# Low halves of the weights: all 1024 columns of a unit on VectorE instead of 640 on VectorE and 384 on GpSimd

### What is the reference?

```python
h = rmsnorm(x, norm_mix_g)
z = h @ w_in                                  # 1024 x 7936: four mixers' inputs and four gates
a_u, a_v, b_b, b_c, b_x, c_q, c_k, c_v, d_z, gates = split(z)
y_a = gmlp_spatial_gate(a_u, a_v, ...) @ w_a_out
y_b = (b_b * causal_short_conv(b_c * b_x, b_conv)) @ w_b_out
y_c = dilated_mixture(c_q, c_k, c_v, rel_bias) @ w_c_out
y_d = multiscale_pool(d_z, d_w, d_scale) @ w_d_out
g = sigmoid(gates)
x = x + (g0 * y_a + g1 * y_b + g2 * y_c + g3 * y_d) @ w_o
h2 = rmsnorm(x, norm_ff_g)
x = x + square(relu(h2 @ w_ff1)) @ w_ff2      # width 4096 between
out = rmsnorm(x, final_g)
```

### Which lines change?

Columns 640 to 1023 of the low half go from POOL to DVE: DVE's instruction now covers all 1024 columns, and POOL has none. The two semaphores (`w_lo_dve`, `w_lo_pool`) become one (`w_lo_done`); SP and PE wait for it alone, and PE waits for the whole unit wherever it used to wait for its first columns. `SPLIT` is renamed `CUT`, with the same value, and only cuts the output.

```diff
-SPLIT = 640
+CUT = 640
...
-OUT_PARTS = (slice(0, SPLIT), slice(SPLIT, D))
+OUT_PARTS = (slice(0, CUT), slice(CUT, D))
...
@@ raw (SP)
                 elif u >= RAW_SLOTS + HEAD_UNITS:
-                    sp.wait_ge(w_lo_dve, u - RAW_SLOTS - HEAD_UNITS + 1)
-                    sp.wait_ge(w_lo_pool, u - RAW_SLOTS - HEAD_UNITS + 1)
+                    sp.wait_ge(w_lo_done, u - RAW_SLOTS - HEAD_UNITS + 1)
...
@@ gpsimd
-            def low(u):
-
-                pool.wait_ge(w_hi_done, u - HEAD_UNITS + 1)
-                raw, s, c = u % RAW_SLOTS, u % SLOTS, slice(SPLIT, UNIT)
-                pool.tensor_tensor(w_lo[:, s, c], w_raw[:, raw, c], w_hi[:, s, c].bitcast(F32), ALU.subtract).then_inc(w_lo_pool, 1)
-
-            def lows(first, last):
-                for u in range(first, last):
-                    low(u)
...
-            lows(HEAD_UNITS, SLOTS)
...
-            lows(SLOTS, U["V0", 0] + SLOTS + 1)
...
-            lows(U["V0", 0] + SLOTS + 1, U["D", 1] + SLOTS + 1)
...
             doubled(sums_of[4], sums_of[2], 2)
-            low(U["Bc", 0] + SLOTS)
-            low(U["Bc", 1] + SLOTS)
             doubled(sums_of[8], sums_of[4], 4)
...
-                lows(done, last)
-                done = last
                 pool.wait_ge(y_used, Y_ORDER.index((n, b)) + 1)
...
-            lows(done, N_UNITS)
...
@@ tensor
-            def weights(u, end=UNIT):
-                pe.wait_ge(w_lo_dve, u - HEAD_UNITS + 1)
-                if end > SPLIT:
-                    pe.wait_ge(w_lo_pool, u - HEAD_UNITS + 1)
+            def weights(u):
+                pe.wait_ge(w_lo_done, u - HEAD_UNITS + 1)
...
@@ vector
                     dve.wait_ge(w_hi_done, u - HEAD_UNITS + 1)
-                    raw, s, c = u % RAW_SLOTS, u % SLOTS, slice(0, SPLIT)
-                    dve.tensor_tensor(w_lo[:, s, c], w_raw[:, raw, c], w_hi[:, s, c].bitcast(F32), ALU.subtract).then_inc(w_lo_dve, 1)
+                    raw, s = u % RAW_SLOTS, u % SLOTS
+                    dve.tensor_tensor(w_lo[:, s, :], w_raw[:, raw, :], w_hi[:, s, :].bitcast(F32), ALU.subtract).then_inc(w_lo_done, 1)
```

More of the change, by code:

```diff
@@ L246, in build @@
         consts_set, dw_zero, ws_masked = sem("consts_set"), sem("dw_zero"), sem("ws_masked")
-        w_hi_done, w_lo_dve, w_lo_pool = sem("w_hi_done"), sem("w_lo_dve"), sem("w_lo_pool")
+        w_hi_done, w_lo_done = sem("w_hi_done"), sem("w_lo_done")
         x_first, h_first = sem("x_first"), sem("h_first")
@@ L409, in _ @@
             doubled(sums_of[4], sums_of[2], 2)
-            low(U["Bc", 0] + SLOTS)
-            low(U["Bc", 1] + SLOTS)
             doubled(sums_of[8], sums_of[4], 4)
             pool.tensor_tensor(sums_of[16][:, :, 8:], sums_of[8][:, :, 8:], sums_of[8][:, :, 0:NEAR - 8], ALU.add).then_inc(sums_set, 1)
-            low(U["Bx", 0] + SLOTS)
-            low(U["Bx", 1] + SLOTS)
             def tapped(back):
@@ L430, in _ @@
                                pattern=[[0, 4], [1, P]], channel_multiplier=-1).then_inc(ws_masked, 1)
-            done = U["Bx", 1] + SLOTS + 1
             adds = [(n, b) for n, b in Y_ORDER if b in (1, 2)]
             for i, (n, b) in enumerate(adds):
-                last = U[f"Y{n}_{b}", 0] + SLOTS - ((n, b) == (0, 2))
-                lows(done, last)
-                done = last
                 pool.wait_ge(y_used, Y_ORDER.index((n, b)) + 1)
@@ L521, in columns @@
                     u = U[work, k // 4]
-                    weights(u, (k % 4 + 1) * WIDTH)
+                    weights(u)
                     mm = by_acts(dst, u, slice(k % 4 * WIDTH, (k % 4 + 1) * WIDTH), lambda part_: feat[:, part_, k, toks], k == 0, k == KT - 1)
@@ L552, in own_columns @@
                         k = 2 * i + kk
-                        weights(U[name, i], (kk + 1) * HALF)
+                        weights(U[name, i])
                         mm = by_acts(dst, U[name, i], slice(kk * HALF, (kk + 1) * HALF), lambda part_: feat[:, part_, k, own], k == 0, k == KT - 1)
@@ L762, in branch_out @@
                 for k in range(2):
-                    weights(U[name, 0], (k + 1) * HALF)
+                    weights(U[name, 0])
                     mm = by_acts(dst, U[name, 0], slice(k * HALF, (k + 1) * HALF), lambda part_: branch[pos][:, part_, k, :], k == 0, k == 1)
@@ L859, in _ @@
                             k = 4 * i + 2 * ii + kk
-                            weights(u, (kk + 1) * HALF)
+                            weights(u)
                             mm = by_acts(hidden_bank[j], u, slice(kk * HALF, (kk + 1) * HALF), lambda part_: feat[:, part_, k, h2T_cols], k == 0, k == KT - 1)
@@ L876, in _ @@
                             width = FINAL[n][0].stop - FINAL[n][0].start
-                            weights(u, at + width)
+                            weights(u)
                             mm = by_acts(result[n][:, 0:width], u, slice(at, at + width),
```

### What does the profiler show before the change?

One profiled execution on the slowest core, in us unless ns is written; L12 is line 12 of the kernel. 1 busy time (PEld: TensorE's weight loads), 2 busy tenths in 40 slices (PEclk: granted clock), 3 DMA queues, 4 the chain that ended last, 5 costly groups with the idle time before them and its releaser, 6 DMA issues.

```text
span 389.5 us, 5563 instructions; the slowest of 8 cores (384.3 to 389.5 us)
## 1 busy us (share of the span) xinstructions
PE 351.9 (90%) x1918; PEld 301.1 (77%) x1918; DVE 292.7 (75%) x386; ACT 207.9 (53%) x277; POOL 226.5 (58%) x167
## 2 busy tenths in 40 slices
PE   1999998999999999888998968878799999998992
PEld 1999998999789998867787946556588877766882
DVE  1896049521863039799789989999878988999996
ACT  3991037211290066673663547655477875687571
POOL 0004024100384039694866457599789999999894
PEclk9999999999899999999998999999699999999998
DMA  6999303410345689778997533787989999899901
GB/s 188 308 297 291 118 20 98 157 54 2 114 105 133 137 225 313 259 254 257 250 329 252 166 117 131 260 296 237 300 272 317 303 336 314 299 318 320 358 34 55
DMA packets 26658, 83.66 MB, mean 215 GB/s; under 512 B 3431, under 2 KB 6759, under 8 KB 26632
## 3 DMA queue, kind: packets, MB, share of 16 engines
q1 hardware_dynamic: 26632, 83.31, 67.0%
HBM read 82.14 MB, written 1.16 MB: 214 GB/s over the span
## 4 chain that ended last, share of the span: by engine, by line
PE 49%; DVE 38%; issue 5%; ACT 5%; DMA 1%; SPq 0%; ACTq 0%; DVEq 0%
DVE w_lo L898 24%; PE banks L485 8%; PE banks L486 8%; PE banks L487 8%; PE banks L502 4%; PE banks L505 4%; PE banks L508 4%; ACT w_hi L1347 3%; PE banks L626 2%; PE banks L628 2%; PE banks L627 2%; DMA w_raw<-in_w 1%; PE banks L731 1%; DVE bias L1066 1%; DVE late L1215 1%
## 5 line engine op out<-in xcount | busy, mean ns | idle before, releaser
L377 POOL TENSOR_TENSOR w_lo<-w_raw,w_hi 128x384 fp32r<-128x384 f32 x140 | 207.5, 1511 | 128.9 <-ACT w_hi L1347 128.8
L898 DVE TENSOR_TENSOR w_lo<-w_raw,w_hi 128x640 fp32r<-128x640 f32 x140 | 181.8, 1335 | 60.5 <-ACT w_hi L1347 58.8
L1347 ACT ACTIVATE w_hi<-w_raw 128x1024 fp32r<-128x1024 f32 x140 | 140.9, 1052 | 55.9 <-PE banks L487 26.0
L485 PE MATMUL banks<-w_hi,features 128*128 128x512 f32 (+1 forms) x336 | 125.5, 374 | 10.5 <-DVE w_lo L898 8.4
L487 PE MATMUL banks<-w_hi,features 128*128 128x512 f32 (+1 forms) x336 | 120.3, 358 | 0.0
L486 PE MATMUL banks<-w_lo,features 128*128 128x512 f32 (+1 forms) x336 | 120.2, 358 | 0.0
L485 PEld LDWEIGHTS banks<-w_hi,features 128*128 128x128 f32 x336 | 68.7, 204 | 31.8 <-issue 16.3
L487 PEld LDWEIGHTS banks<-w_hi,features 128*128 128x128 f32 x336 | 68.8, 205 | 8.1
L486 PEld LDWEIGHTS banks<-w_lo,features 128*128 128x128 f32 x336 | 68.8, 205 | 5.5 <-issue 0.2
L502 PE MATMUL banks<-w_hi,features 128*128 128x256 f32 x64 | 17.8, 402 | 7.9 <-DVE w_hi L943 7.9
L502 PEld LDWEIGHTS banks<-w_hi,features 128*128 128x128 f32 x64 | 16.5, 330 | 7.9 <-DVE w_hi L943 7.9
(11 more groups left out here) (227 smaller groups left out, 440.4 us busy)
## 6 DMA issues: line engine op xcount, KB each, us to landing
w_raw<-in_w SPq DMA_DIRECT2D x140, 512.0 KB, 5.8
x_raw<-in_xT SPq DMA_DIRECT2D x7, 512.0 KB, 9.7
w_raw<-in_w SPq DMA_DIRECT2D x8, 128.0 KB, 8.3
dist_scratch<-dist_sb SPq DMA_DIRECT2D x3, 208.0 KB
x_raw<-in_xT SPq DMA_DIRECT2D x2, 256.0 KB, 4.3
bias<-dist_scratch SPq DMA_DIRECT2D x4, 128.0 KB, 3.9
bias<-dist_scratch SPq DMA_DIRECT2D x8, 64.0 KB, 4.4
tail<-in_x_own SPq DMA_DIRECT2D x1, 512.0 KB, 8.3
```

What stands on the lines that cost most here:

```text
L377: pool.tensor_tensor(w_lo[:, s, c], w_raw[:, raw, c], w_hi[:, s, c].bitcast(F32), ALU.subtract).then_inc(w_lo_pool, 1)
L485: pe.matmul(dst, act(0), w_hi[:, s, c], start=first, stop=False)
L898: dve.tensor_tensor(w_lo[:, s, c], w_raw[:, raw, c], w_hi[:, s, c].bitcast(F32), ALU.subtract).then_inc(w_lo_dve, 1)
L1347: act.activation(w_hi[:, s, :], w_raw[:, raw, :], ACT.Copy).then_inc(w_hi_done, 1)
```

### How long did it take before?

| | |
|---|---|
| time, median of 3 runs | 388.73 us (388.09 to 394.63) |
| span of the profiled execution, slowest core (3) | 389.5 us |
| spans of all cores in it | 384.3 to 389.5 us |
| its own time outside the span | not given |
| PE / DVE / ACT / POOL busy | 351.9 / 292.7 / 207.9 / 226.5 us (90 / 75 / 53 / 58%) |
| DMA | 83.66 MB, 215 GB/s over the span |
| L377, POOL, low half, x140 | 207.5 us busy, 1511 ns mean |
| L898, DVE, low half, x140 | 181.8 us busy, 1335 ns mean |
| L1347, ACT, high half, x140 | 140.9 us busy, 1052 ns mean |

### What happened to the run time?

The kernel now needs 5.5% less time.

The kernel after takes 375.26 us in the median of five runs (367.54 to 375.76), the kernel before 389.29 us beside it. In three of the five runs cores 0 and 1 were granted a PE clock of 0.91 to 0.92 where the other six had 0.99 or 1.00; without these the ratio is 0.9445, with a 95% interval of 0.9404 to 0.9486. That is 5.5% or 21.6 us less, where 17.1 us had been forecast. In the profiled execution the cores span 362.0 to 365.4 us; the rows after are of its slowest core, number 0, those before of core 3.

What follows compares the result with a forecast made beforehand. DVE, taking turns with POOL, was taken as the bound where PE idles; elsewhere PE was full. Terms -0.6 - 4.0 - 6.0 - 6.5 = -17.1 us from 388.7 gave 371.6, stated as 371.5 us; range 364 to 379.

Steps and rivals of the forecast that it cites:

- The price of the instruction: All 1024 columns on DVE: 1.22 us duration, 1.14 us start to start, against 1.57 us in a burst with POOL.
- 53 to 104 us: Norm factors and diagonals: two stalls of 0.7 us go, two subtractions cost 0.8 us more; net -0.6, bounds -1.0 and +0.8.
- 104 to 141 and 182 to 208 us: Stretches where PE is busy all the time, so 0; bounds 0 and -0.5 us.
- 141 to 182 us: Stage with 3.9 us of idle PE; DVE could be 5.3 us faster; -4.0 taken, bounds -5.3 and -2.
- 208 to 278 us: Stage where DVE does everything in sequence: savings of -7.7 us, 1.7 put back, -6.0; bounds -9 and -3.
- The 1.7 us that I put back: 208 to 278 us: allowance for about two meetings of 0.8 us between DVE and POOL's remaining work.
- 278 to 382 us: Feed-forward loop: DVE stops being the bound, PE next, DMA close behind; -6.5 taken, bounds -3 and -9.
- 4.8 us of the DMA at 336 GB/s: Feed-forward loop: gain if 336 GB/s is the most there is, 77 us shrinking to 72.2.
- 9.1 at PE's pace: Feed-forward loop: gain in us if 5.5 cycles fall from 13.2 to PE's 11.52 us each, 72.50 to 63.4 us.
- rival (a): DMA becomes the loop's bound: at 325 GB/s the loop wins 2.4 us, whole 375.7, up to 379; chance 0.16.
- (b): Later first column: PE waits an extra 0.4 us at each of 25 restarts, 10 us longer, 398.7 us; chance 0.05.
- (c): Long subtractions stretch by themselves, not through POOL: 2.5 us for 1024 columns, 445 us or more; chance 0.02.

Runs made afterwards that it cites:

- memset: Kernel after, but POOL fills an unread tile of 384 columns with zeros three times in place of each old subtraction: 381.47 us, 0.9752 of before.
- idle reader: DVE makes all 1024 columns; POOL, at its old places, subtracts a constant SBUF tile from itself into an unread tile: 415.14 us, 1.0613 of before.
- 832 columns: Kernel before with 832 columns of the low half on DVE and 192 on POOL: 380.15 us, 0.9733 of before.
- less DMA: Kernel after, loading only 768 of 1024 columns for feed-forward units from the ninth on: 376.75 us (kernel after 380.7, on another chip).
- two parts: Kernel after, but DVE makes each low half in two instructions (640, 384 columns), PE waiting for the first where it used to: 380.39 us against 380.7.

### Why was the prediction right, point by point?

**The price of the instruction.** 1.22 us from L935 and from the two lengths of the same subtraction: 1.219 us measured. The memset and the idle reader show why it was longer before, turns between two engines that read SBUF. The sum of the turns is smaller than I took it for other sizes: three kernels have the shortest duration of DVE and that of POOL, added and less 0.25 us, as their step. Before that is 0.81 + 1.00 and 1.57 us, with the second reader 1.20 + 0.83 and 1.77, with 832 columns 1.01 + 0.59 and 1.36.

**53 to 104 us.** Forecast -0.6, measured 51 to 50.0, -1.0, which is all that PE had idled; the L984 that had a stall (1137 ns) now has 459 ns at most. The single terms of the -0.6 can't be told apart in a stage that PE now fills.

**104 to 141 and 182 to 208 us.** Forecast 0, measured -0.6 and 0.0 (PE was full). The cores of one execution differ by as much: 36.1 to 37.3 us in either kernel.

**141 to 182 us.** Forecast -4.0, measured -5.6. Here a term was mis-sized: I had bounded the gain by the 3.9 us in which PE idles in the profile and called what its modelled ends hide a rest. That rest was 1.7 us: the same matmuls are busy for 37.12 us before and 35.40 after, at a clock of 1.00 in both. DVE's own relief (5.3 us) would have been nearly the right number.

**208 to 278 us.** Forecast -6.0, measured -8.7, near the bound of -9. The listed parts that were looked at came: L1221 0.8 us each, L912 0.78, L1194 0.7. The 1.7 us that I put back for meetings with POOL's remaining work were too much, though POOL still works 11.84 us in this stage and four of the low halves take 1.7 to 2.1 us. And PE's clock there is 1.00 where it was 0.94: the gaps in which it fell are gone. Core 0 of the kernel before had 0.98 there and took 68.8 us, 1.2 less than core 3. So about 1.2 of the 2.7 us that the forecast lacked are the clock of the profiled core, and the rest is mainly what I put back.

**278 to 382 us.** Forecast -6.5, measured -6.9. From the mark of 309.48 us in the earlier trace rows to the end there were 72.50 us; from its counterpart at 291.02 us there are 358.56 - 291.02 = 67.54 now, 5.0 less. That is near the 4.8 us of the DMA at 336 GB/s, not the 9.1 at PE's pace. The other 1.9 us of the stage came ahead of that mark, where I had put nothing, and they are mostly the half clock with which core 3 of the kernel before entered the stage. So that 6.5 met 6.9 on the profiled cores is partly luck; against the 101.7 us of the other seven cores the kernel after wins 3.9 to 7.6 us by core, 6.5 in the middle and 3.9 and 5.0 on its two slowest.

Two steps of the working were wrong here. 336 GB/s was not the most that the core kept over 10 us: from 360 to 370 us it kept 356. The price came out all the same, as no core kept more than 335 over the 66 us of the loop. And the last transfers are not well ahead of the last matmul: they hold up the end, where the forecast at PE's pace counted 2.2 us of gain (1.5 cycles) and none came. So rival (a)'s mechanism is there, the DMA does bound the second half of the loop, though not at the 325 GB/s for which it was priced.

**The sum.** By terms 17.1, by the profile 389.5 - 365.4 = 24.1 us, by the ratio 21.6. The profile has more since its slowest core before (span 389.5, clock 0.973) had more time at half clock than the others; the middle core of a die went from 384.8 or 385.8 to 363.8 us. I took the stage lengths of the slowest core for the kernel's. The profile's 24.1 also holds 0.6 us ahead of 53 us and 0.7 behind 382 us, put at nothing; both are within the spread of the cores. (In the chances, slower has 0.06 where (b) and (c) add up to 0.07.)

**Rivals (b) and (c)** fell: the kernel with a wait for the first columns alone was no faster, and the instruction has its own length in 136 of 140 units; the other four lie between 233 and 252 us, where POOL does work of its own. The range of 364 to 379 us held the time. What it did not foresee is that the gain depends on the clock: where the slower cores were granted 0.92 the same change is worth 2.6%, outside what my terms say, because I had looked only at how a change of the load acts on the clock's gaps, not at what the kernel has left if the clock is low.

### What carries over to other kernels?

Where two engines show a wide spread of durations on the same instruction and equal start-to-start times in bursts, add their shortest durations: if the sum, less some 0.25 us here, is the step, they take turns, and dividing the work costs more than it saves (1.57 us a unit against 1.14); count also the small operations that stand behind them. After such a gain, ask for the next two bounds with their numbers (here DMA 12.3 and PE 11.52 us a cycle), as slack that one engine's slowness gave to the others is what hid a low clock. Compare two runs' stages on cores of the same granted clock, as two of the differences in time here (less DMA, two parts) came out of the clock. Look at a second core before the slowest one's stages are taken for the kernel's. A bound on a stage's gain from PE's idle time is too low when the ends of matmuls are modelled.

### What did the runs show of the hardware that I had not expected?

A granted clock between the two levels of 1.2 and 2.4 GHz, with PE full. Of the kernel before, core 0, and of the kernel after, core 4, in the experiments:

```profile
310.00:364.00 54.00, 54.00 (x265) 47.30 (x264) 50.69 (x44) 38.44 (x46) 49.60 (x33) 0.81 0.96 319
```

```profile
280.00:360.00 80.00, 80.00 (x392) 69.96 (x391) 67.51 (x67) 59.25 (x68) 0.00 (x0) 0.81 0.96 317
```

The loop's cycle is 13.17 us there against 11.52. The 0.84 to 0.92 of whole stages are means of such stretches and of others at 1.00; the stage from Bc to wo_11, in which PE idles, has 1.00 in the kernel after (its rows above). With less work for PE, two matmuls for three, no core shows 0.81 in the loop: the 0.97 of core 0 is 1.00 but for 3.4 us at half clock.

A single column on DVE took 936 ns beside POOL and 159 without; the chain of three such steps (0.78, 0.93 and 0.94 us) cost 2.65 us, more than two whole units at 1.22.
